# The weight stream of a decoder layer in DMAs of 3 MB instead of 2 MB

## The chip, the cores and the metric

The kernel runs on the 8 cores of one Trainium2 chip, all at once, each with its own inputs and its own columns of the output. The metric is the device time of one execution in microseconds (us), that of the slowest core. Before the change it is 446.36 us, the median of 3 runs (446.34 to 446.96).

## The reference, cut to what matters

One decoder layer on 256 tokens of width 2048: two attention branches that read one projection of the normed input, merged by sigmoid gates, an output projection, a residual, and a second gated term.

```
h    = RMSNorm(x)                                  # 256 x 2048
proj = h @ w_in                                    # split into q, k, v, gates of both branches
kc, vc = compress(nkc), compress(nvc)              # silu(blk @ w1) @ w2
o_nsa = nsa(q, kc, vc, ks, vs, kw, vw, gates) * silu(nz)
o_dsa = dsa(q, k, v, indexer)                 * silu(dz)
y = sigmoid(mg_nsa) * (o_nsa @ w_up_nsa) + sigmoid(mg_dsa) * (o_dsa @ w_up_dsa)
x = x + y @ w_out
x = x + (p @ w_ple_proj) * sigmoid(RMSNorm(x) @ w_ple_gate)
```

All is float32. Every weight is used once, so each core reads its share of the weights from HBM (the chip's large memory) once, some 147 MB, and multiplies it with a few rows that stay in SBUF (the core's own memory).

## The kernel before, in words

Two cores share 64 tokens, and each of them has one half of the columns. All weights are cut into chunks. A chunk is 128 partitions x 2048 float32: 8 KB in each partition, 1 MB in all. The chunks are numbered 0 to 142 in the order in which TensorE (PE) uses them, and stand in a ring of 12 slots in SBUF; chunk c goes into slot c % 12. The blocks that the text speaks of, with their chunk numbers:

| Block | Chunks | What PE does with a chunk |
|---|---|---|
| small, iq, nq | 0; 1 to 8; 9 to 16 | plain products, 8 matmuls a chunk (`own`, L887) |
| kc | 17 to 20 | a key block: 24 matmuls a chunk (`every`, L906 to L908) |
| nz, mg0 | 21 to 36 | plain |
| ks | 37 to 40 | a key block |
| c1, c2, dq | 41 to 48; 49 to 56 | compression (L922); plain |
| dk | 57 to 60 | a key block |
| dz | 61 to 68 | plain |
| kw | 69 to 72 | a key block |
| mg1, mg2, mg3 | 73 to 96 | plain, with the attention's steps between the chunks |
| un0 to ud1, out0, out1 | 97 to 112, 113 to 128 | plain; the end of the stream `in_w_stream` |
| ple, ga, gb | 129; 130 to 142 | plain, from other tensors, one DMA a chunk, as before |

In a key block ScalarE (ACT) first rounds the landed chunk into `w_hi` (L427) and VectorE (DVE) forms the rest in `w_lo` (L722), before PE can begin on the chunk.

One loop on SyncE's queue (SP, L294 to L300) issues all these DMAs in the order of the chunks. A DMA that brings n chunks from c on waits until its last slot is free, which is when `chunk_used`, the count of the chunks that PE is through with, has reached `c + n - 12`. So the DMA that brings chunks 84 and 85 is issued when PE has finished chunk 73. Nothing else holds back the DMAs; they queue on the same 16 DMA engines and run one after the other. A DMA's semaphore counts up when the whole of it has landed, so all its chunks become usable at the same time. PE waits in `chunk(c)` for the count that `LANDING` gives, ACT in `high_parts`.

Before, chunk 1 and chunk 128 come alone and the 126 chunks between in pairs, each pair a DMA of 2 MB. The host lays the stream out so that a partition's two chunks stand next to each other: one row of 16 KB a partition.

Of the kernel before, what the change touches and what calls it, by code (L numbers as in the profile page):

```python
# [25 lines left out]
P = 128  # L26
# [34 lines left out]
CHUNK = 4 * N  # L61

BLOCKS = [("small", 1), ("iq", 8), ("nq", 8), ("kc", 4), ("nz", 8), ("mg0", 8), ("ks", 4), ("c1", 4), ("c2", 4),
          ("dq", 8), ("dk", 4), ("dz", 8), ("kw", 4), ("mg1", 8), ("mg2", 8), ("mg3", 8),
          ("un0", 4), ("ud0", 4), ("un1", 4), ("ud1", 4), ("out0", 8), ("out1", 8), ("ple", 1), ("ga", 8), ("gb", 5)]
START, END = {}, {}
N_CHUNKS = 0
# [2 lines left out]
    N_CHUNKS += _n  # L70
N_COMMON = START["out0"] - 1
RING = 12
PAIRED = range(2, N_COMMON + 16, 2)
LOADS = [(c, 2 if c in PAIRED else 1) for c in range(N_CHUNKS) if c - 1 not in PAIRED]


def _landings():

    count, of = [0] * RING, {}
    for first, n in LOADS:  # L80
        count[first % RING] += 1
# [34 lines left out]
def build(nc, x_t, vec_d, p_t, w2_d, w_small, w_stream, w_gate, w_ple, out):  # L116
    ctx = ExitStack()

    def sb(name, shape, stack=None, dtype=F32):
        return (stack or ctx).enter_context(nc.sbuf_tensor(name, shape, dtype))  # L120
# [4 lines left out]
    with ctx:  # L125
        with ExitStack() as raw:
            ring = sb("ring", [P, RING, CHUNK], raw)
# [143 lines left out]
            return (TURN[name] + t) % NACC  # L271

        sources = {0: w_small}
        for c in range(1, 1 + N_COMMON + 16):
            at = (c - 1) * P * CHUNK
            n = 2 if c in PAIRED else 1
            if c - 1 not in PAIRED:
                sources[c] = w_stream[at:at + n * P * CHUNK].rearrange("(p n) -> p n", p=P)
        sources[START["ple"]] = w_ple[0]
        at = 0  # L280
        for name, (cols, kts) in GATES.items():
# [8 lines left out]
        @block.sync  # L290
        def _(sp):
            for c in range(2):
                sp.dma_start(hT[:, 8 * c:8 * c + 8, :], x_t[c].rearrange("p (k t) -> p k t", t=T)).then_inc(x_in[c], 16)
            for c, n in LOADS:  # L294
                if c + n > RING:

                    sp.wait_ge(chunk_used, c + n - RING)
                src, slot = sources[c], c % RING
                dst = ring[:, slot:slot + 2, :].rearrange("p c n -> p (c n)") if n == 2 else ring[:, slot, 0:src.shape[-1]]
                sp.dma_start(dst, src).then_inc(landed[slot], 16)  # L300

            for n, name, half in ((0, "ga", 0), (0, "ga", 1), (1, "gb", 0)):
                cols = GATES[name][0]
                sp.wait_ge(out_ready, n + 1)
                sp.dma_start(out[:, half * N + cols.start:half * N + cols.stop],
                             g_t[half * OWN:(half + 1) * OWN, cols]).then_inc(stored, 16)
            sp.wait_ge(stored, 64)
# [88 lines left out]
        def _(act):  # L396
# [177 lines left out]
            for name, (cols, _) in GATES.items():  # L574
                act.wait_ge(chunk_used, END[name])
                s.activation(g_t[:, cols], acc[bank_of(name)][:, 0:cols.stop - cols.start], ACT.Tanh, scale=half_rstd[:, 0:1]).then_inc(g_tanh, 1)
# [6 lines left out]
        def _(dve):  # L583
# [266 lines left out]
            for n, (cols, _) in enumerate(GATES.values()):  # L850
                dve.wait_ge(g_tanh, n + 1)
                v.scalar_tensor_tensor(out=g_t[:, cols], in0=g_t[:, cols], scalar=1.0, in1=ple[:, cols], op0=ALU.add,
                                       op1=ALU.mult).then_inc(g_step, 1)
                dve.wait_ge(g_step, n + 1)
                v.tensor_tensor(g_t[:, cols], g_t[:, cols], x2[:, 0, cols], ALU.add).then_inc(out_ready, 1)
# [308 lines left out]
CORES = 8  # L1164


def _paired_rows(chunks):

    chunks = np.ascontiguousarray(chunks)
    for c in PAIRED:  # L1170
        chunks[c - 1:c + 1] = chunks[c - 1:c + 1].transpose(1, 0, 2).reshape(2, P, CHUNK)
    return chunks.reshape(-1)


# [80 lines left out]
```

## Time and profile before

| | |
|---|---|
| median of the runs | 446.36 us |
| the profiled execution, its own time | 447.05 us |
| its span on the slowest core (core 7), first to last instruction | 445.3 us |
| spans of the eight cores | 440.9 to 445.3 us |
| PE busy, share of the span | 380.1 us, 85% |
| DVE, ACT, POOL busy | 111.1, 87.4, 18.7 us |
| read from HBM per core | 146.99 MB |
| mean rate over the span | 331 GB/s |

The profile is of one execution, 0.69 us slower than the median of the runs; 1.75 us of its time lie outside the span of core 7. A row of the windows view gives, for a stretch of the span, the busy time of each engine, then the clock granted to TensorE (1.00 is all of it), the mean busy share of the 16 DMA engines, and what they moved. "DMA to landing" is the time from the issue on SP's queue to the arrival of the last byte, the waiting behind earlier DMAs included.

### The profile page before, as it was taken

Reading aid. Unit: us, or ns where it says so; the run is one execution under the profiler, and the core shown is the slowest. Engines: PE = TensorE matmul, PEld = TensorE weight load, DVE = VectorE, ACT = ScalarE, POOL = GpSimd, SP = SyncE. Lnnn points to the kernel's source line nnn. Section 1 sums busy time; section 2 is a strip of 40 time slices with the busy share of each in tenths; the row PEclk is TensorE's granted clock in tenths of the full one; section 3 lists DMA queues with packets and bytes.
Section 4 is the critical chain, followed back from the end, with each engine's and each line's share of the span. In section 5 each row is a group of like instructions: output and inputs, shape, how many; then the busy total and the mean of one; then the engine's idle time right before and its main releaser. Section 6 shows DMA issues by size and latency. Waiting matters only on the chain.

```text
span 445.3 us, 4620 instructions; the slowest of 8 cores (440.9 to 445.3 us)
## 1 busy us (share of the span) xinstructions
PE 380.1 (85%) x1965; PEld 193.7 (43%) x1965; DVE 111.1 (25%) x231; ACT 87.4 (20%) x151; POOL 18.7 (4%) x49
## 2 busy tenths in 40 slices
PE   0599996999968996769999999999997768877856
PEld 0594333883315862128844863444432213222223
DVE  2924213580004410025214222313110101010101
ACT  2803114302104210123215313213310000000000
POOL 3001000104000010001010001000000000000010
PEclk9999898999898897998899899999999898869999
DMA  7999999999999999999999999999999999999994
GB/s 216 337 340 332 343 330 341 336 350 339 333 340 344 324 344 341 346 333 341 347 339 349 336 346 336 343 333 340 346 336 340 350 330 350 339 344 335 336 330 143
DMA packets 12581, 147.55 MB, mean 331 GB/s; under 512 B 1552, under 2 KB 1936, under 8 KB 3856
## 3 DMA queue, kind: packets, MB, share of 16 engines
q1 hardware_dynamic: 12048, 146.84, 97.4%
q10 hardware_dynamic: 512, 0.42, 0.4%
q8 instruction: 15, 0.25, 0.2%
q14 instruction: 6, 0.05, 0.0%
HBM read 146.99 MB, written 0.26 MB: 331 GB/s over the span
## 4 chain that ended last, share of the span: by engine, by line
PE 46%; DMA 39%; DVE 7%; issue 4%; ACT 4%; POOL 0%; DVEq 0%; ACTq 0%
DMA ring<-in_w_stream 32%; PE acc L887 18%; PE acc L906 7%; PE acc L908 7%; PE acc L907 7%; DMA ring<-in_w_gate 5%; PE acc L942 2%; DMA vec<-in_vec 2%; DVE w_lo L722 2%; PE aux_s L1059 2%; ACT prob L543 1%; DVE x_own L604 1%; ACT w_hi L427 1%; PE acc L922 1%; DVE sq_sum L613 1%
## 5 line engine op out<-in xcount | busy, mean ns | idle before, releaser
L887 PE MATMUL acc<-ring,h_own 128*64 128x512 f32 x576 | 137.9, 623 | 11.2 <-DMA ring<-in_w_stream 11.2
L887 PEld LDWEIGHTS acc<-ring,h_own 128*64 128x64 f32 x576 | 39.6, 142 | 88.9 <-issue 72.0
L906 PE MATMUL acc<-w_hi,hT_hi 128*128 128x512 f32 x128 | 53.9, 421 | 6.3 <-DVE w_lo L722 6.3
L908 PE MATMUL acc<-w_lo,hT_hi 128*128 128x512 f32 x128 | 53.4, 417 | 0.0
L907 PE MATMUL acc<-w_hi,hT_lo 128*128 128x512 f32 x128 | 53.2, 415 | 0.0
L722 DVE TENSOR_TENSOR w_lo<-ring,w_hi 128x2048 fp32r<-128x2048 f32 x16 | 36.6, 2291 | 61.8 <-ACT w_hi L427 61.8
L427 ACT ACTIVATE w_hi<-ring 128x2048 fp32r<-128x2048 f32 x16 | 30.6, 1915 | 60.8 <-DMA ring<-in_w_stream 30.9
L887 PE MATMUL acc<-ring,oT 128*64 128x512 f32 x128 | 33.3, 669 | 10.5 <-DMA ring<-in_w_stream 10.4
L887 PE MATMUL acc<-ring,yT 128*64 128x512 f32 x128 | 33.9, 676 | 8.0 <-DMA ring<-in_w_stream 8.0
L906 PEld LDWEIGHTS acc<-w_hi,hT_hi 128*128 128x128 f32 x128 | 26.2, 205 | 16.2 <-issue 9.7
L908 PEld LDWEIGHTS acc<-w_lo,hT_hi 128*128 128x128 f32 x128 | 26.1, 204 | 5.7
L907 PEld LDWEIGHTS acc<-w_hi,hT_lo 128*128 128x128 f32 x128 | 26.2, 204 | 5.4
L942 PE MATMUL acc<-ring,hT 128*128 128x64 f32 x64 | 14.2, 423 | 16.0 <-DMA ring<-in_w_small 15.9
L887 PEld LDWEIGHTS acc<-ring,oT 128*64 128x64 f32 x128 | 9.4, 150 | 32.9 <-issue 17.0
L887 PEld LDWEIGHTS acc<-ring,yT 128*64 128x64 f32 x128 | 9.7, 155 | 29.4 <-issue 17.3
L887 PE MATMUL acc<-ring,x2T 128*64 128x384 f32 (+1 forms) x128 | 16.2, 387 | 5.6 <-DMA ring<-in_w_gate 5.1
L942 PEld LDWEIGHTS acc<-ring,hT 128*128 128x128 f32 x64 | 13.8, 331 | 16.2 <-DMA ring<-in_w_small 15.9
L818 DVE SCALAR_TENSOR_TENSOR mg_t<-mg_t,acc 128x512 f32<-128x512 f32 x4 | 2.8, 688 | 43.7 <-PE acc L887 43.7
L887 PEld LDWEIGHTS acc<-ring,x2T 128*64 128x64 f32 x128 | 7.5, 136 | 13.9 <-DMA ring<-in_w_gate 7.6
L922 PE MATMUL acc<-ring,xf 128*32 128x256 f32 x128 | 8.7, 429 | 2.4 <-DMA ring<-in_w_stream 2.4
L405 ACT ACTIVATE yT<-aux_t 128x512 f32<-128x512 f32 x2 | 1.2, 597 | 47.8 <-PE aux_t L931 47.8
L829 DVE TENSOR_SCALAR x<-acc 128x512 f32<-128x512 f32 x2 | 1.4, 692 | 34.3 <-PE acc L887 34.3
(192 smaller groups left out, 240.3 us busy)
## 6 DMA issues: line engine op xcount, KB each, us to landing
ring<-in_w_stream SPq DMA_DIRECT2D x63, 2048.0 KB, 25.6
ring<-in_w_gate SPq DMA_DIRECT2D x8, 768.0 KB, 27.1
hT<-in_x_t SPq DMA_DIRECT2D x2, 1024.0 KB, 9.6
ring<-in_w_stream SPq DMA_DIRECT2D x2, 1024.0 KB, 23.5
ring<-in_w_gate SPq DMA_DIRECT2D x3, 512.0 KB, 24.0
ring<-in_w_ple SPq DMA_DIRECT2D x1, 1024.0 KB, 30.8
ring<-in_w_small SPq DMA_DIRECT2D x1, 832.0 KB, 14.3
ring<-in_w_gate SPq DMA_DIRECT2D x2, 256.0 KB, 20.8
```

Source lines behind the costliest of these rows:

```text
L427: s.activation(w_hi[:, i % HI, :], ring[:, c % RING, :], ACT.Copy).then_inc(w_rounded, 1)
L543: s.activation(prob[:, br, :], prob[:, br, :], ACT.Exp, bias=neg_mx[:, br:br + 1], accum_out=rowsum[:, br + 1 if br < 2 else 3:br + 2 if b ...
L604: v.scalar_tensor_tensor(out=x_own[:, kts, :], in0=src, scalar=one, in1=x_own[:, kts, :], op0=ALU.mult, op1=ALU.add).then_inc(x_picked if ...
L613: v.tensor_reduce(sq_sum[:, c, :], sq[:, c % 2, :].rearrange("p (k t) -> p t k", k=4), AXX, ALU.add).then_inc(sq_summed, 1)
L722: v.tensor_tensor(w_lo[:, slot, :], ring[:, slot, :], w_hi[:, i % HI, :].bitcast(F32), ALU.subtract).then_inc(w_split, 1)
L887: e = mm.matmul(o[half * OWN:(half + 1) * OWN, 0:width], src[:, kt, :], w[:, (2 * k + half) * width:(2 * k + half + 1) * width], start=(kt ...
L906: mm.matmul(o[t][:, :], high, w_hi[:, i % HI, cols], start=(kt == 0), stop=False)
L907: mm.matmul(o[t][:, :], low, w_hi[:, i % HI, cols], start=False, stop=False)
L908: e = mm.matmul(o[t][:, :], high, w_lo[:, slot, cols], start=False, stop=(kt == KD - 1))
L922: e = mm.matmul(o[tile * NBP:(tile + 1) * NBP, 0:HID], xf[:, kv, pos, :], w[:, k * HID:(k + 1) * HID], start=(pos < 4), stop=(pos >= CLEN ...
L942: mm.matmul(o[:, t * ID:(t + 1) * ID], hT[:, kt, t * P:(t + 1) * P], w[:, kt * SMALL:kt * SMALL + ID], start=(kt == 0), stop=(kt == KD - 1))
L1059: e = mm.matmul(aux[b][half * OWN:(half + 1) * OWN, out_cols], stationary[:, half * OWN:(half + 1) * OWN], moving[half], start=starts[0], ...
```

## The change

The stream's chunks come in threes: chunks 1 and 2 in one DMA of 2 MB, then 3 to 5, 6 to 8 and so on to 126 to 128 in 42 DMAs of 3 MB, with one row of 24 KB a partition. The host lays the stream out for it, and the loop on SP waits for `c + 3 - 12`. Twelve slots hold four such groups, so no group goes around the ring's end. Chunk 0 and chunks 129 to 142 are as they were.

```diff
-PAIRED = range(2, N_COMMON + 16, 2)
-LOADS = [(c, 2 if c in PAIRED else 1) for c in range(N_CHUNKS) if c - 1 not in PAIRED]
+GROUP = 3
+N_STREAM = N_COMMON + 16
+STREAM = [(c, min(GROUP - c % GROUP, N_STREAM + 1 - c)) for c in range(1, N_STREAM + 1) if c == 1 or c % GROUP == 0]
+LOADS = [(0, 1)] + STREAM + [(c, 1) for c in range(N_STREAM + 1, N_CHUNKS)]
...
-        for c in range(1, 1 + N_COMMON + 16):
+        for c, n in STREAM:
             at = (c - 1) * P * CHUNK
-            n = 2 if c in PAIRED else 1
-            if c - 1 not in PAIRED:
-                sources[c] = w_stream[at:at + n * P * CHUNK].rearrange("(p n) -> p n", p=P)
+            sources[c] = w_stream[at:at + n * P * CHUNK].rearrange("(p n) -> p n", p=P)
...
-                dst = ring[:, slot:slot + 2, :].rearrange("p c n -> p (c n)") if n == 2 else ring[:, slot, 0:src.shape[-1]]
+                dst = ring[:, slot:slot + n, :].rearrange("p c n -> p (c n)") if n > 1 else ring[:, slot, 0:src.shape[-1]]
...
-    for c in PAIRED:
-        chunks[c - 1:c + 1] = chunks[c - 1:c + 1].transpose(1, 0, 2).reshape(2, P, CHUNK)
+    for c, n in STREAM:
+        chunks[c - 1:c - 1 + n] = chunks[c - 1:c - 1 + n].transpose(1, 0, 2).reshape(n, P, CHUNK)
```

SP's instructions at the start and through the stream, before (a row's numbers are partitions x elements of a DMA, then how many follow one another):

```order
L300 DMA ring<-in_w_small 128x1664
L300 DMA ring<-in_w_stream 128x2048
L300 DMA ring<-in_w_stream 128x4096 x5
L300 DMA ring<-in_w_stream 128x4096 [waits chunk_used] x58
L300 DMA ring<-in_w_stream 128x2048 [waits chunk_used]
L300 DMA ring<-in_w_ple 128x2048 [waits chunk_used]
L300 DMA ring<-in_w_gate 128x1536 [waits chunk_used] x8
```

And the same place now:

```order
L300 DMA ring<-in_w_small 128x1664
L300 DMA ring<-in_w_stream 128x4096
L300 DMA ring<-in_w_stream 128x6144 x3
L300 DMA ring<-in_w_stream 128x6144 [waits chunk_used] x39
L300 DMA ring<-in_w_ple 128x2048 [waits chunk_used]
L300 DMA ring<-in_w_gate 128x1536 [waits chunk_used] x8
```

The 65 DMAs of the stream have become 43, and 39 of them wait for freed slots where 59 did. The instructions of the other engines are the same and in the same order; only the counts that they wait for on the landing semaphores differ.

## Rows read from the trace of the kernel before

**Rows 1.** The page: span, DMA busy tenths and rate in 40 slices, and totals.
```profile
span 445.3 us, 4620 instructions; the slowest of 8 cores (440.9 to 445.3 us)
...
DMA  7999999999999999999999999999999999999994
GB/s 216 337 340 332 343 330 341 336 350 339 333 340 344 324 344 341 346 333 341 347 339 349 336 346 336 343 333 340 346 336 340 350 330 350 339 344 335 336 330 143
DMA packets 12581, 147.55 MB, mean 331 GB/s; under 512 B 1552, under 2 KB 1936, under 8 KB 3856
```

**Rows 2.** Spans and granted clocks: the slowest core and one of the faster die.
```profile
core 0: 441.9 us, clock 0.942
...
core 7: 445.3 us, clock 0.936
```

**Rows 3.** The page's DMA issues: form, count, KB each, median us to landing.
```profile
ring<-in_w_stream SPq DMA_DIRECT2D x63, 2048.0 KB, 25.6
```

**Rows 4.** Waits of core 7: engine, line, released by: us in total, times, longest.
```profile
SPq L300 <- PE acc L887: 279.5, 61, 32.2
...
PE acc L887 <- DMA ring<-in_w_stream: 29.6, 17, 3.2
```

**Rows 5.** Windows of core 7: busy us of engines, PE clock, DMA share, GB/s.
```profile
14.00:20.00 6.00, 4.05 (x19) 4.06 (x20) 5.79 (x10) 4.70 (x9) 0.00 (x0) 1.00 1.04 351
...
300.00:400.00 100.00, 83.93 (x425) 29.68 (x420) 12.95 (x47) 9.39 (x30) 0.00 (x0) 0.90 1.00 341
422.00:432.00 10.00, 6.50 (x38) 2.32 (x34) 0.10 (x1) 0.17 (x1) 1.15 (x4) 1.00 1.00 337
436.00:442.00 6.00, 5.43 (x72) 3.75 (x68) 1.11 (x2) 0.76 (x2) 0.00 (x0) 1.00 0.44 150
```

**Rows 6.** Line 300 from 95 to 340 us: its issues, and from issue to landing.
```profile
L300 SPq DMA_DIRECT2D ring<-in_w_stream x41: 327/328/328, 102.2 to 337.4; - x41
...
DMA to landing us min/median/max: 15.6/23.1/34.0
```

**Rows 7.** Line 300, four issues each by itself: when, and its landing.
```profile
L300 SPq DMA_DIRECT2D ring<-in_w_stream x1: 328/328/328, 168.2 to 168.2; - x1
...
DMA to landing us min/median/max: 33.0/33.0/33.0
...
L300 SPq DMA_DIRECT2D ring<-in_w_stream x1: 328/328/328, 247.3 to 247.3; - x1
...
DMA to landing us min/median/max: 22.5/22.5/22.5
...
L300 SPq DMA_DIRECT2D ring<-in_w_stream x1: 328/328/328, 258.9 to 258.9; - x1
...
DMA to landing us min/median/max: 16.5/16.5/16.5
...
L300 SPq DMA_DIRECT2D ring<-in_w_stream x1: 328/328/328, 266.3 to 266.3; - x1
...
DMA to landing us min/median/max: 15.6/15.6/15.6
```

**Rows 8.** The chain that ended last, where dk starts: start, us, what.
```profile
166.09 29.15 DMA ring<-in_w_stream
195.26 1.92 ACT w_hi L427
197.21 2.30 DVE w_lo L722
```

**Rows 9.** Windows of dk with dz, and of kw, on core 7.
```profile
199.60:241.00 41.40, 41.36 (x170) 25.63 (x170) 13.48 (x11) 13.06 (x13) 2.60 (x5) 0.89 1.00 342
241.00:264.40 23.40, 23.40 (x100) 19.05 (x99) 7.05 (x4) 5.11 (x4) 0.00 (x0) 0.93 1.00 341
```

**Rows 10.** The chain's out1 after its last wait; the output stores' (L305) landing.
```profile
410.81 5.39 PE acc L887 x24
...
DMA to landing us min/median/max: 1.8/2.2/2.2
```

More of the change, by code:

```diff
@@ L1164, with _grouped_rows @@
 CORES = 8
-def _paired_rows(chunks):
+def _grouped_rows(chunks):
     chunks = np.ascontiguousarray(chunks)
-    for c in PAIRED:
-        chunks[c - 1:c + 1] = chunks[c - 1:c + 1].transpose(1, 0, 2).reshape(2, P, CHUNK)
+    for c, n in STREAM:
+        chunks[c - 1:c - 1 + n] = chunks[c - 1:c - 1 + n].transpose(1, 0, 2).reshape(n, P, CHUNK)
     return chunks.reshape(-1)
@@ L1222 @@
             "x_t": np.ascontiguousarray(xt.reshape(2, P, 8 * T)), "gains": gains, "w_small": np.ascontiguousarray(small),
-            "w_stream": _paired_rows(np.concatenate([parts[name] for name, _ in BLOCKS if name in parts]
+            "w_stream": _grouped_rows(np.concatenate([parts[name] for name, _ in BLOCKS if name in parts]
                                                     + [_chunks(wo[:, own], 2), _chunks(wo[:, other], 2)], axis=0)),
```

## The prediction

> **What bounds the kernel now.** I read the page's slices first. From the second to the next to last of the 40, each DMA digit is 9 and the rate stays between 324 and 350 GB/s [rows 1]. The windows say it more sharply: over 100 us the 16 DMA engines have a busy share of 1.00 at 341 GB/s [rows 5]. The waits come next. SP's queue waits 279.5 us for PE to free slots at plain chunks alone, and PE waits for landings in its turn [rows 4]. One might take this for a ring in which each side holds up the other, so the question is whether the DMA queue ever runs empty. It does not: the middle one of the 63 DMAs of 2 MB takes 25.6 us from issue to landing [rows 3], and of the 41 issues between 102.2 and 337.4 us the shortest takes 15.6 us from issue to landing [rows 6]. A transfer of 2 MB alone needs 2.097 MB / 341 GB/s = 6.15 us, so even that one stood some 9.4 us behind others. SP's waits therefore cost nothing, and PE's waits are the slack of an engine that is faster than the stream. The kernel's time is the bytes over the rate, with a head of some us (the rate is lower in the first slice) and a tail behind the last landing. PE matters in one way only: if it frees slots so late that the queue empties.
>
> **The change part by part.**
>
> *Rate.* The bytes are the same. What changes is the length of a row, 24 KB for 16 KB. If shorter rows cost something, the gate weights (rows of 6 KB) show it: 337 GB/s in 422 to 432 us, beside 341 in the stream, 1.2% less [rows 5]. A megabyte is 171 rows at 6 KB, 64 at 16 KB and 43 at 24 KB. If 107 fewer rows bring 1.2%, 21 fewer bring 0.24%. The stream is 134.2 MB, at 341 GB/s 394 us, so that is -0.9 us. The row on the other side is 14 to 20 us, with rows of 6.5 and 8 KB: 351 GB/s, 2.9% more than at 16 KB [rows 5]. If 64 fewer rows a megabyte cost 2.9%, 21 fewer cost 1.0%, +3.8 us. Both windows are short, and single slices of the steady stream scatter by as much as either effect [rows 1], so I take 0, the value of the long row, and keep -0.9 and +3.8 for the range. I double the lower end to -1.9, since one 10 us window is little to go by.
>
> The Trainium skill ("DMA: Bandwidth & Descriptors", section Bandwidth) has a rule in favour of size: one transfer costs about 2 us plus its bytes over 436 GB/s, so 1 MB alone runs at 341 GB/s and 16 MB at 425. Taken as it stands it would give back 2 us for each of 22 DMAs that go, 44 us. The trace does not agree for a queue that is kept full: with 2 MB pieces the engines' share is 1.00, and no time is left between pieces for such a cost [rows 5]. The skill's "HBM Reference", section Access, says why more is not to be had: with both cores of a pair streaming, each gets about 358 GB/s. The 341 of the trace is 5% under that.
>
> *Issues.* 22 DMAs less on SP. An issue takes 0.33 us [rows 6] on a queue that otherwise waits: 0.
>
> *Later landings.* The first chunk of a group now lands with its third, up to two chunks (2 x 3.07 us) later than its own bytes. Where PE is ahead of the stream this makes it wait, without any effect on the DMAs. It counts where a key block begins and PE then works without a pause until slots are short. That place is dk. Before, its first chunk (57) landed with 56 at 195.2 (166.09 + 29.15), and ACT and DVE needed 1.92 and 2.30 us, so that PE began at 199.6 [rows 8]. Now 57 comes with 58 and 59. The pair 58, 59 was issued at 168.2 and took 33.0 us, so the group lands at 201.2, 6.0 us later [rows 7]. From 199.6 to 264.4, through dk, dz and kw, PE was busy 64.76 of 64.80 us [rows 9]: there is no pause in which to win the 6 us back, and each slot of these blocks comes free 6 us later. At kc the first chunk is the last of its group (15 to 17) and nothing moves. At ks it is 3 us, absorbed by the light blocks c1 and c2 behind it. At kw (69 to 71) the late landing is hidden by the lateness that PE has already.
>
> *Coarser refills.* A group of three waits for one more freed slot. Both effects add up around 265 to 275 us. Before, chunks 82 and 83 were issued at 258.9, when PE was through with chunk 71, and 84 and 85 at 266.3, with chunk 73 [rows 7]. Now:
>
> - group 81 to 83 is issued when chunk 71 is done, at 258.9 + 6.0 = 264.9. The queue before it ends with chunk 80. The pair 80, 81 landed at 247.3 + 22.5 = 269.8, so chunk 80 is in at 269.8 - 3.1 = 266.7. Left in the queue: 1.8 us.
> - group 84 to 86 is issued when chunk 74 is done: 266.3 + 1.7 for a plain chunk at full clock + 6.0 = 274.0. Chunk 83 is in at 258.9 + 16.5 = 275.4. Left: 1.4 us.
>
> Before, the thinnest place had 9.4 us. From issue to landing the thinnest would now be 1.4 + 9.2 (3.146 MB at 341) = 10.6 us. How long after an issue the first data moves no row shows by itself; the smallest stores land 1.8 us after theirs, transfer included [rows 10], which bounds it. With about 1.5 us the queue is just not empty; with 1.8 it stands still for 0 and 0.4 us. I put 0.2 us in the sum, and 0 and 0.8 for the range.
>
> The landing is that of the slowest of 16 engines; others are ahead. At the end of the kernel this shows: between 436 and 442 us the share is 0.44, so that an average engine is idle for 3.4 of the last 6 us [rows 5]. Engines that are ahead by some 3 us run out of work at the two refills, for up to 3.4 + 1.5 - 1.4 = 3.5 us. For the slowest engine that costs nothing as such; if the others' idle bandwidth goes to it or to the neighbour core, it is even won back. I take 0.2 us of it, with ends of -1 and +3.5.
>
> *The end.* 126 to 128 land together. Before, the last long PE piece of out1 began at 410.8 and took 5.39 us for three chunks [rows 10]; now the three start at about 413.6, when 128 lands, 2.8 us later. Behind it come the gate chunks, during which PE is busy 6.50 of 10 us [rows 5]; 2.8 us are won back in some 8 us, well before the last chunks at 440. Cost 0; if the cover were missing, 2.8 us.
>
> *Sum.* The profiled execution: 447.05 + 0 + 0.2 + 0.2 = 447.45 us. It ran 0.69 above the median of the runs, so against the median 446.36 + 0.4 = 446.8 us. What a measurement of this kernel can tell from no change is 0.2%, 0.9 us: this counts as the same.
>
> **The rivals.**
>
> *The queue runs dry (slower).* Place: SP's wait at the groups from 69 to 95. Mechanism: PE holds back slots for the key blocks, SP has one slot more to wait for, and the DMA engines stand. For it: the margins of 1.8 and 1.4 us above, and the groups around them, 3 to 4 us, of which any slower PE stretch takes its part; the slow die's cores set the time [rows 2]. Against it: an issue needs to be only 1.5 us early. It decides when PE is more than 0.3 us later at 265 us than I have it. Each microsecond beyond stands once at the thinnest refill, since a pause in the stream also gives PE the time back. At 2 us of further lateness, with the fast engines' 3.5 us half lost, it is 1.5 to 3.5 us: 447.9 to 449.9, say 448.8.
>
> *Longer rows are slower (slower).* The 351 GB/s of the short rows is the sign for it. +3.8 us: 450.2.
>
> *Longer rows are faster.* The 337 GB/s of the 6 KB rows is the sign for it. -0.9 to -1.9 us, with a little less for the refills: 444.8. Against it: the steady rate is the same in all parts of the stream, and short rows were faster once.
>
> *PE becomes the bound at the end.* It would be 2.8 us, 449.2, if the gate chunks left it no slack; the 3.5 us of idle PE in 10 speak against it.
>
> **How the numbers follow.** The forecast (no change that can be told, 446.8) has 0.46. Dry queue 0.22, slower rows 0.07, the end 0.03: 0.32 for slower. Faster rows, or engines that are kept closer together by the refills, 0.22. The forecast's own range is 445.5 to 447.3. To hold 8 in 10 it has to reach into both sides: 444.4 (-1.9) and 449.6, which takes in most of the dry queue and leaves out most of the slower rows.
>
> **What the changed profile would show.** Right: the DMA share stays at 1.00 and the rate at 338 to 343 GB/s in the stream's windows; the shortest time from issue to landing of a group falls from 15.6 to 10 to 12 us, at the issues around 265 and 274; dk's first split starts near 201.3; out1 ends near 419.0 and the last chunk is done near 441.8 as before. Wrong: a share below 0.97 around 265 to 280 us and a landing within 9.5 us of its issue (dry queue), or a rate that has moved by over 0.5% in a window where PE is waiting (rows' length), or a last gate chunk that PE, not a landing, holds up.

## The result: 0.7% slower

The kernel after takes 450.36 us (median of 4 runs, 449.6 to 451.6), the kernel before beside it 446.66 us: a ratio of 1.0073, with a 95% interval of 1.0050 to 1.0096. By the ratio that is 3.3 us slower (3.7 between the medians), where no change that can be told was forecast and 449.6 was the upper end. Ratios here and below leave out runs in which one half of the chip was disturbed; a median quoted beside one can include them.

The page after, for its slowest core, which is now core 3 (the span, then the 40 slices of 11.2 us each):

```profile
span 448.9 us, 4598 instructions; the slowest of 8 cores (442.9 to 448.9 us)
...
PEclk9999887688888888886999999999999898989999
DMA  7999999995999999999989999999999999999995
GB/s 215 328 342 348 337 326 346 346 335 184 301 339 335 353 341 341 346 339 353 348 313 323 335 352 337 332 340 352 344 347 344 332 353 339 346 352 341 327 338 196
DMA packets 9412, 147.54 MB, mean 329 GB/s; under 512 B 1200, under 2 KB 1584, under 8 KB 3504
```

The packets have fallen from 12581 to 9412 and the bytes are the same [rows 1], so the change does what it says. But there is a hole in the DMA row that was not there: slice 10 has a 5 and 184 GB/s, the next 301. That is the stretch from 101 to 112 us. Later there is a weaker one, an 8 and 313 to 323 GB/s in slices 21 and 22, 224 to 247 us. Outside the holes the rate is no lower than before; from 300 to 400 us it is a little higher, 345 against 341 [rows 5]. And the PE clock is 8 where it was mostly 9. The windows view of core 3 after (columns as in rows 5) shows the hole itself:

```profile
98.00:102.00 4.00, 4.00 (x17) 3.32 (x16) 3.79 (x11) 0.00 (x0) 0.00 (x0) 0.81 1.01 352
102.00:104.00 2.00, 2.00 (x9) 1.69 (x8) 1.86 (x7) 0.00 (x0) 0.00 (x0) 0.81 0.65 270
104.00:106.00 2.00, 2.00 (x9) 1.64 (x9) 1.86 (x7) 0.00 (x0) 0.00 (x0) 0.81 0.12 49
106.00:108.00 2.00, 2.00 (x12) 1.51 (x12) 1.76 (x6) 0.06 (x1) 0.00 (x0) 0.81 0.00 0
108.00:110.00 2.00, 2.00 (x10) 0.55 (x10) 0.00 (x0) 1.69 (x3) 0.00 (x0) 0.81 0.57 172
...
300.00:400.00 100.00, 82.10 (x452) 31.12 (x450) 13.07 (x49) 9.84 (x32) 0.00 (x0) 0.96 1.00 345
```

From 104 to 108 us the DMA engines have next to nothing to do, while PE is busy all the time. The issues of line 300 say why (core 3 after, stretches with a single issue each: when, and its landing):

```profile
L300 SPq DMA_DIRECT2D ring<-in_w_stream x1: 328/328/328, 88.0 to 88.0; - x1
...
DMA to landing us min/median/max: 18.6/18.6/18.6
...
L300 SPq DMA_DIRECT2D ring<-in_w_stream x1: 328/328/328, 107.4 to 107.4; - x1
...
DMA to landing us min/median/max: 13.2/13.2/13.2
```

The group 27 to 29 was issued at 88.0, when PE was through with chunk 17, and landed at 106.6 (88.0 + 18.6). It was the last one in the queue. The next, 30 to 32, waits for chunk 20, the last of the key block kc, and could only be issued at 107.4. It landed 13.2 us later, 4.0 us more than its own 9.2 us, and these 4 us are not waiting in a queue: the queue was empty. The engines did not stop together either. By the shares above, the average engine was idle for 0.7 us of the first 2 us window, 1.8 of the second, 2.0 of the third and 0.9 of the fourth, 5.4 us in all, although the landing is counted only 0.8 us before the issue. In windows of half a microsecond on this core nothing is moved from 105.5 to 109.5: the engines stop about 1 us before the landing is counted, and start about 2 us after the issue. (A row of 24 KB occupies one engine for some 1.1 us at this rate, so these edges are no sharper than that.)

### The profile page after: what moved, and what is told of

Its sections match the earlier page's. It is cut to its first block, busy times and chain, and to the rows that moved or that the text cites. A ratio compares the mean times of both kernels' runs of the same rounds, so it can differ in the third digit from the quotient of the medians.

```text
span 448.9 us, 4598 instructions; the slowest of 8 cores (442.9 to 448.9 us)
## 1 busy us (share of the span) xinstructions
PE 386.9 (86%) x1965; PEld 198.8 (44%) x1965; DVE 111.0 (25%) x231; ACT 87.0 (19%) x151; POOL 18.6 (4%) x49
## 2 busy tenths in 40 slices
DMA packets 9412, 147.54 MB, mean 329 GB/s; under 512 B 1200, under 2 KB 1584, under 8 KB 3504
## 4 chain that ended last, share of the span: by engine, by line
PE 48%; DMA 41%; DVE 3%; ACT 3%; issue 3%; POOL 0%; SPq 0%; DVEq 0%; ACTq 0%
DMA ring<-in_w_stream 33%; PE acc L887 16%; PE acc L906 8%; PE acc L908 7%; PE acc L907 7%; DMA ring<-in_w_gate 5%; DMA ring<-in_w_small 3%; PE acc L942 3%; PE acc L922 2%; DVE w_lo L722 2%; PE aux_s L1059 1%; ACT w_hi L427 1%; ACT prob L543 1%; PE acc L949 1%; PE aux_t L957 1%
## 5 line engine op out<-in xcount | busy, mean ns | idle before, releaser
L887 PE MATMUL acc<-ring,h_own 128*64 128x512 f32 x576 | 145.3, 653 | 5.0 <-DMA ring<-in_w_stream 4.9
L887 PEld LDWEIGHTS acc<-ring,h_own 128*64 128x64 f32 x576 | 41.2, 146 | 87.2 <-issue 78.3
L906 PE MATMUL acc<-w_hi,hT_hi 128*128 128x512 f32 x128 | 55.5, 433 | 9.5 <-DVE w_lo L722 9.5
L908 PE MATMUL acc<-w_lo,hT_hi 128*128 128x512 f32 x128 | 54.5, 426 | 0.0
L907 PE MATMUL acc<-w_hi,hT_lo 128*128 128x512 f32 x128 | 54.4, 425 | 0.0
L887 PE MATMUL acc<-ring,yT 128*64 128x512 f32 x128 | 31.0, 627 | 12.0 <-DMA ring<-in_w_stream 12.0
L887 PE MATMUL acc<-ring,oT 128*64 128x512 f32 x128 | 31.8, 649 | 10.1 <-DMA ring<-in_w_stream 10.1
L906 PEld LDWEIGHTS acc<-w_hi,hT_hi 128*128 128x128 f32 x128 | 27.1, 212 | 19.2 <-issue 13.4
L907 PEld LDWEIGHTS acc<-w_hi,hT_lo 128*128 128x128 f32 x128 | 27.2, 213 | 5.7
L908 PEld LDWEIGHTS acc<-w_lo,hT_hi 128*128 128x128 f32 x128 | 27.0, 211 | 5.9
## 6 DMA issues: line engine op xcount, KB each, us to landing
ring<-in_w_gate SPq DMA_DIRECT2D x2, 256.0 KB, 19.3
```

The source lines that it names most:

```text
L887: e = mm.matmul(o[half * OWN:(half + 1) * OWN, 0:width], src[:, kt, :], w[:, (2 * k + half) * width:(2 * k + half + 1) * width], start=(kt ...
L906: mm.matmul(o[t][:, :], high, w_hi[:, i % HI, cols], start=(kt == 0), stop=False)
L907: mm.matmul(o[t][:, :], low, w_hi[:, i % HI, cols], start=False, stop=False)
L908: e = mm.matmul(o[t][:, :], high, w_lo[:, slot, cols], start=False, stop=(kt == KD - 1))
```

## The experiments

In the texts on record, theory A is the dry queue, B that rows of 24 KB are moved more slowly, C that the lower clock belongs to the chip, D that the longer rows are moved faster.

### The kernel before on such a chip

The first profile of before has mean clocks of 0.935 to 0.958, the kernel after 0.88 to 0.91. So the unchanged kernel was profiled again.

> The kernel before, unchanged, for its profile beside the next ones on the same chip. If the low TensorE clock is the chip's (theory C): mean clocks near 0.91, PE through with chunk 20 some 2 to 5 us later than the 99.8 of the first profile, and still no dip of the DMA share, as its refill at that place asks only for chunk 19. If the clock is the change's: clocks of 0.94 to 0.96 as in the first profile.

It took 445.5 us, with clocks of 0.911 to 0.923; each of the 17 runs of before beside it has a mean over its cores of 0.91 to 0.92. The profile that the prediction was made from is the exception. Windows of core 7 in the new profile of before, around the place of the hole, and the issues of line 300 between 84 and 112 us:

```profile
86.00:102.00 16.00, 16.00 (x62) 13.30 (x62) 10.75 (x22) 2.35 (x2) 0.00 (x0) 0.81 1.00 343
102.00:110.00 8.00, 8.00 (x34) 3.58 (x34) 2.21 (x8) 1.75 (x3) 0.00 (x0) 0.81 1.00 332
...
DMA to landing us min/median/max: 11.7/14.1/21.8
```

The DMA share is 1.00: on core 7 the pairs do not run dry here. But the shortest way from issue to landing is 11.7 us, of which 6.15 are the transfer itself: 5.5 us of queue, where the first profile had 15.6 - 6.15 = 9.4 at its thinnest [rows 6], and at another place. TensorE was granted 0.81 through kc. Core 3 of the same profile is nearer still to the edge. Its pair 30, 31, which waits for chunk 19, and its windows behind it:

```profile
L300 SPq DMA_DIRECT2D ring<-in_w_stream x1: 327/327/327, 98.3 to 98.3; - x1
...
DMA to landing us min/median/max: 11.5/11.5/11.5
...
104.00:106.00 2.00, 2.00 (x11) 1.09 (x11) 1.08 (x3) 0.82 (x2) 0.00 (x0) 0.81 1.05 344
106.00:108.00 2.00, 2.00 (x10) 0.67 (x8) 0.00 (x0) 0.94 (x2) 0.00 (x0) 0.81 0.85 303
108.00:110.00 2.00, 2.00 (x10) 0.65 (x8) 0.00 (x0) 0.00 (x0) 0.00 (x0) 0.81 0.85 188
```

The next pair lands 10.3 us after its issue, and the share is already below 1.00. So the kernel before was at the edge, and the profile on the faster clock did not show it. The lower clock is not the change's in its larger part, as before has it too on each chip used from here on. The change adds a little (0.89 to 0.91 for before's 0.91 to 0.92, same chip), and the next runs tell which part of it: with the late landings alone the mean over the cores is 0.87 to 0.89, with the coarser waits alone it stays at 0.91. Why late landings lower it is not shown.

### Which part of the change does it

Three kernels keep the 2 MB pairs with their 16 KB rows and take over the waits of the threes: SP's, the landings', or both.

```diff
                 if c + n > RING:
-                    sp.wait_ge(chunk_used, c + n - RING)
+                last = 3 * (c // 3) + 2 if 1 <= c <= N_COMMON + 16 else c + n - 1
+                last = max(last, c + n - 1)
+                if last + 1 > RING:
+                    sp.wait_ge(chunk_used, last + 1 - RING)
```

> As before, only SP waits for one more freed slot at each pair that begins with a chunk divisible by 6. Landings are as before. Theory A with the refill as its main part: 1 to 3 us slower than before, a dip of the DMA share near 100 to 120 us. Theory A with the late landings as its main part: within 0.9 us of before. Theory B: as before, 446.4 to 446.9.

Measured: 449.09 us, 1.0070 (1.0047 to 1.0094). Two windows of its slowest core, core 0, with the dip where theory A has it, and then one of core 5:

```profile
100.00:110.00 10.00, 10.00 (x41) 5.49 (x41) 4.52 (x15) 1.76 (x3) 0.00 (x0) 0.81 0.60 203
110.00:120.00 10.00, 10.00 (x44) 3.64 (x42) 0.00 (x0) 1.12 (x2) 5.42 (x8) 0.81 0.99 293
...
104.00:108.00 4.00, 4.00 (x19) 1.26 (x19) 0.31 (x1) 1.75 (x3) 0.00 (x0) 0.81 0.54 188
```

One more freed slot at every third pair is enough to lose 3.1 us, with not a byte moved differently. Core 5 shows that a queue need not be empty for that: its pair 30, 31 was issued at 103.8, 2.0 us before the pair ahead of it landed at 105.8, and the average engine still stood for 1.8 of the 4 us shown.

```diff
-    return of
+    return {c: of[min(3 * (c // 3) + 2, N_COMMON + 16)] if 1 <= c <= N_COMMON + 16 else of[c] for c in of}
```

> As before, only every chunk of the stream counts as landed when the last chunk of its group of three has; SP's waits are those of before. If the late landings alone slow PE so much that the queue runs dry: 1 to 3 us slower. If they need the coarser refill beside them: within 0.9 us of before, with dk starting some 6 us later on PE and a mean clock below before's, since PE works in longer bursts with longer pauses.

Measured: 450.52 us, 1.0093 (1.0072 to 1.0115), with DMA shares of 0.77 and 0.73 in the same two windows of core 1. So late landings do not need the coarser refill beside them. But this kernel delays more than the threes: where a group's last chunk is the first of a pair, it counts as landed only with that pair, one chunk later. PE is through with chunk 17 at 88.9 us here (mean of the eight cores, read from SP's next issue), against 84.2 in the second profile of before and 86.3 after. So the 0.93% shows that late landings can do it; their part in the threes is smaller by that measure, and no run gives it.

> The pairs of before (2 MB DMAs, rows of 16 KB), but with the waits of the threes: SP waits for one more freed slot at each pair that begins with a chunk divisible by 6 (30 and 31 among them), and every chunk of the stream counts as landed only when the last chunk of its group of three has. Theory A (the DMA queue runs dry at the coarse refills because PE is late): as slow as the threes, 449.5 to 450.5 us, with a stretch of low DMA share between 100 and 120 us and a group around chunk 30 that lands late. Theory B (rows of 24 KB are moved more slowly): no slower than before, 446.4 to 446.9, no low share. Theory C (the lower TensorE clock of the run after is the chip's or the moment's and carries the loss): mean clock near 0.90 here and in before alike.

Measured: 454.44 us, 1.0173 (1.0148 to 1.0198). The windows of its slowest core have shares of 0.29 and 0.84. The dry queue is there, and the two parts, 0.70% + 0.93%, add up to the 1.73% within the intervals. It is also 3 to 4 us worse than the threes themselves. Part of that may be the extra chunk of delay; how much these runs do not say. It was the first sign that the 24 KB rows give something back.

### The threes again, and where they lose

> The changed kernel, unchanged. Theory A: 1.005 to 1.010 of before, with 3 to 6 us of idle DMA between 100 and 120 us on every core. Theory D (rows of 24 KB are moved a little faster, and this gives back part of the dry stretch): between 300 and 410 us a chunk takes 3.06 us here and 3.08 in the kernel before, 0.5 to 1% less; theory B has it the other way round.

Measured: 1.0102 (1.0063 to 1.0141). Windows of 4 us from 104 on, of core 0, the slowest, and then of core 3:

```profile
core 0: us, PE busy (x) PEld busy (x) DVE busy (x) ACT busy (x) POOL busy (x), PEclk, DMA share, GB/s
...
104.00:108.00 4.00, 4.00 (x19) 2.34 (x20) 2.20 (x8) 1.61 (x3) 0.00 (x0) 0.81 0.06 18
108.00:112.00 4.00, 4.00 (x18) 1.23 (x16) 0.00 (x0) 0.15 (x1) 0.00 (x0) 0.81 1.05 356
112.00:116.00 4.00, 4.00 (x20) 1.71 (x18) 0.00 (x0) 1.12 (x2) 1.79 (x3) 0.81 1.01 307
...
core 3: us, PE busy (x) PEld busy (x) DVE busy (x) ACT busy (x) POOL busy (x), PEclk, DMA share, GB/s
...
104.00:108.00 4.00, 4.00 (x17) 1.29 (x17) 0.36 (x1) 1.76 (x3) 0.00 (x0) 0.81 0.84 295
108.00:112.00 4.00, 4.00 (x22) 1.71 (x18) 0.00 (x0) 0.47 (x1) 0.00 (x0) 0.81 1.05 436
```

This is something I had only half in view. The cores run dry at about the same time, but not equally long. Core 3, where the group 30 to 32 was issued at 103.9, moves 436 GB/s from 108 to 112; core 0, where it was issued at 105.9, has 356 there. The spans differ in the same sense:

```profile
core 0: 449.0 us, clock 0.896
core 1: 444.7 us, clock 0.902
core 2: 447.8 us, clock 0.895
core 3: 442.8 us, clock 0.904
```

In the profile of before on the same chip the eight spans lie between 441.1 and 443.7; here between 442.8 and 449.0. Their mean rises from 442.5 to 445.2, by 2.7 us, and the slowest by 5.3. Over the undisturbed runs beside them it is 2.5 us for the mean span and 4.4 for the slowest core (442.9 to 445.4 and 444.7 to 449.1). A time is that of the slowest core, so unevenness adds to the idle time. The Trainium skill ("HBM Reference", section Specifications (TRN2)) describes a share that could cause it: the two cores of a pair split one memory's bandwidth, some 358 GB/s each, and a core streaming alone gets about 425. The trace agrees with two such levels, 436 after the restart and some 343 in the steady stream. That the fast core took it from a partner is not shown: which cores form a pair stands in no view, and the windows of two cores count from each one's own start.

Three kernels mix group sizes by chunk range, with one line changed. That of the first of them:

```diff
-STREAM = [(c, min(GROUP - c % GROUP, N_STREAM + 1 - c)) for c in range(1, N_STREAM + 1) if c == 1 or c % GROUP == 0]
+STREAM = [(c, n) for lo, hi, n in ((1, 3, 2), (3, 12, 3), (12, 36, 2), (36, 129, 3)) for c in range(lo, hi, n)]
```

> The threes, but chunks 12 to 35 (around the key block kc) come in pairs as before, with the pairs' waits and landings. Theory A with its place at kc: no dry stretch between 100 and 120 us, the loss gone but for 1 to 2 us around 220 to 280 us, 0.998 to 1.003 of before. With theory D besides: 0.993 to 1.000. Theory B: still slower by two thirds or more of the 3 us.

Measured: 1.0054 (1.0034 to 1.0074). The hole at 100 to 110 us is gone (share 0.98 on its slowest core), but not the whole loss.

> Threes up to chunk 56 and from 96 on, with kc among them; chunk 57 alone and pairs from 58 to 95, as in the mixed kernel, from which it differs only in that 12 to 35 come in threes. Theory A with kc as the main place: 1.003 to 1.008, 3 to 5 us of idle DMA between 100 and 120 us and none around 220 us. If dk and kw are the main place: below 1.003.

Measured: 1.0058 (1.0043 to 1.0074), the hole at kc is there (share 0.44 from 100 to 110 us on its slowest core).

> Threes only where PE is in time for the refills (chunks 3 to 11, 36 to 56, 96 to 128); chunk 57, the first of dk, alone; pairs elsewhere (12 to 35, 58 to 95). Theory A alone: no dry stretch, 0.998 to 1.002 of before. With theory D besides: half of the stream gains 0.5 to 1%, 1 to 2 us, 0.995 to 0.998. Theory B: 1.002 to 1.006.

Measured: 1.0004 (0.9992 to 1.0016). So kc is worth about 0.5% and the later blocks dk to mg1, with nothing but the threes left in them, about 0.5% too: two places, each half of the loss. The mixed kernel avoids the second and most of the first (on its slowest core shares of 0.89 and 0.93 from 100 to 120 us are left, at 311 and 292 GB/s), and is level with before. It shows no gain from its threes either.

### Is it PE's lateness?

Two kernels leave out the products with `hT_lo` (L907) in the key blocks, once with threes and once with pairs, so that PE frees the slots sooner.

```diff
                             mm.matmul(o[t][:, :], high, w_hi[:, i % HI, cols], start=(kt == 0), stop=False)
-                            mm.matmul(o[t][:, :], low, w_hi[:, i % HI, cols], start=False, stop=False)
```

> The threes, but the key blocks leave out the products with hT_lo (L907), one third of their matmuls, so that PE frees the slots of kc, dk and kw some 2 us a chunk earlier; all DMAs, waits and rows are those of the change. Theory A (PE's lateness at the key blocks empties the queue): no dry stretch between 100 and 120 us, share 1.00 throughout, and the time within 0.3% of the pairs with the same cut. Theory B (24 KB rows or 3 MB DMAs are slower in themselves): 0.5 to 1% above the pairs with the same cut. Theory D (they are faster): 0.3 to 0.8% below it, with 345 GB/s between 300 and 400 us against 343.

> The kernel before with the same cut (no products with hT_lo in the key blocks). All theories: as the stream bounds it and the queue was full anyway, within 0.3% of before, 445.5 to 447. It is the yardstick for the light threes.

Measured: light threes 444.07 us, 0.9946 (0.9929 to 0.9963); light pairs 445.46 us, 0.9983 (0.9970 to 0.9995), both against the full kernel before. Core 0 of the light threes, the hole's place:

```profile
100.00:108.00 8.00, 8.00 (x36) 2.96 (x34) 2.12 (x7) 1.59 (x3) 1.47 (x3) 0.81 1.00 347
```

The share is 1.00 where the full threes had 0.36 on the same core number, at the same clock of 0.81. With the same DMAs, rows and waits, and only PE earlier, the loss is gone: theory A is shown, and B falls. What is left is a gain: the light threes are 0.37% faster than the light pairs by the ratios (0.16 to 0.58), 1.4 us between the medians. That fits theory D, at the small end, but not by the sign that was set for it: from 300 to 400 us both light kernels move 344 GB/s.

### Rows or DMAs?

> Every chunk of the stream in a DMA of its own, 1 MB with rows of 8 KB; each is issued as soon as its one slot is free. Theory A alone: the queue is never dry and the rate is the same, 0.998 to 1.002 of before, smaller core-to-core differences. Theory D (longer rows are faster): 1.003 to 1.010. Theory B: 0.99 to 0.998.

Measured (`GROUP = 1`): 449.09 us, 1.0055 (1.0038 to 1.0073), and no hole anywhere.

> The kernel before with its 2 MB DMAs, issued and awaited as before, but each DMA moves two rows of 8 KB a partition instead of one of 16 KB (the stream is laid out as for single chunks). If the length of a row sets the rate: as slow as the singles, 1.004 to 1.007, and 339.5 GB/s from 300 to 400 us. If the number of DMAs does: 0.998 to 1.002 and 342.5 to 343.5 GB/s.

```diff
-            sources[c] = w_stream[at:at + n * P * CHUNK].rearrange("(p n) -> p n", p=P)
+            sources[c] = w_stream[at:at + n * P * CHUNK].rearrange("(c p n) -> p c n", c=n, p=P)
...
-                dst = ring[:, slot:slot + 2, :].rearrange("p c n -> p (c n)")
+                dst = ring[:, slot:slot + 2, :]
```

Measured: 449.37 us, 1.0065 (1.0045 to 1.0085). Its number of DMAs is that of before, its rows are those of the singles, and so is its time. So between 8 and 16 KB it is the length of a row that sets the rate, not the number of DMAs. That the same holds from 16 to 24 KB is read by analogy: no run had 3 MB DMAs with shorter rows. Core 0 from 300 to 400 us with rows of 24 KB (the threes again), 16 KB (before, again) and 8 KB (the pairs with short rows):

```profile
300.00:400.00 100.00, 83.16 (x446) 31.28 (x444) 13.08 (x49) 9.84 (x32) 0.00 (x0) 0.93 1.00 346
```
```profile
300.00:400.00 100.00, 77.93 (x411) 27.65 (x407) 11.45 (x34) 6.43 (x19) 0.00 (x0) 0.97 1.00 344
```
```profile
300.00:400.00 100.00, 77.96 (x405) 27.37 (x403) 10.75 (x33) 6.51 (x20) 0.00 (x0) 0.95 1.00 341
```

346, 344 and 341 GB/s, all at a DMA share of 1.00. The means of all eight cores in this window say the same: 345.0 in the threes again, 342.6 in the second profile of before, 339.3 with the short rows. (The light pairs, with 343.9, are as fast here as the light threes with 344.0; that is not explained.) An engine moves 520 rows of the stream in pairs, 1024 in singles and 344 in threes. As an estimate, the singles' +0.55% is 2.5 us over 504 rows, 4.9 ns a row; the light threes' -1.4 us over 176 rows are 8 ns, with an interval that holds 5.

### Can both be had?

> Threes where PE is in time, and finer DMAs only at the places that ran dry or made a key block start late: chunk 18, 30 to 35, 57, 69 to 74 and 81 to 86 alone, 19 with 20 and 58 with 59. If the dry stretch is gone and the gain of the long rows stays: 0.996 to 0.999 of before, idle DMA under 1 us. If the few 1 MB DMAs or the changes of size cost what the threes give: 0.999 to 1.003.

Measured: 447.21 us, 1.0016 (0.9997 to 1.0036). It is not better than before. Its slowest core has no hole at kc (share 0.97 from 100 to 110 us), but from 130 to 200 us this:

```profile
130.00:200.00 70.00, 67.05 (x352) 35.65 (x350) 13.18 (x12) 14.94 (x18) 1.93 (x4) 0.80 0.98 328
```

The threes after have 344 GB/s in that window, with a share of 1.00. The mixed kernel shows the same thing weaker (336, share 0.99). In both, finer DMAs at kc are followed by threes at ks: PE may be late again at ks, where the refill is coarse. That reading is only argued; no run tried ks by itself. It is not all of it either: a share of 0.98 takes 2% off the rate, and 328 is 5% below 344. And from 300 to 400 us, where this kernel has nothing but threes, its eight cores move 342 GB/s on average, against 345 in the threes again. Where the gain of the long rows went here stays open. A ring of 15 slots, which would give each refill three more chunks of queue, does not fit into SBUF beside the other buffers. No version here beats the kernel before.

## Why the prediction was wrong

**The bound.** That the stream bounds the kernel and that SP's waits cost nothing as long as the queue is full was right, and so was the mechanism by which the threes can lose: one slot more to wait for, on top of landings that make PE late. I had it as a rival, with 0.22, at a thinnest place of 1.4 us. It was missed as the forecast for the reasons that follow.

**The place.** "At kc the first chunk is the last of its group and nothing moves." This was the step that failed most, and with it the place of the refill: the two refills worked out were at 265 to 275 us, and that of group 30 to 32, which has to wait for the last chunk of kc, was not. Chunk 17 does land as before. But chunk 15, which is now in its group, landed at 70.2 us, where PE in the second profile of before took it up at about 67.7 without waiting. PE does a round of the indexer behind it, for which ACT has to work before it may round chunk 17. ACT in the kernel before on the low clock (core 7), then after (core 3):

```profile
71.19 1.09 ACT L489 ACTIVATE rel<-aux_s 128x512 f32<-128x512 f32 x2 [4.51 <-PE aux_s L970]
72.16 1.91 ACT L427 ACTIVATE w_hi<-ring 128x2048 fp32r<-128x2048 f32 x1
75.56 1.91 ACT L427 ACTIVATE w_hi<-ring 128x2048 fp32r<-128x2048 f32 x1 [1.49 <-DMA ring<-in_w_stream]
```
```profile
73.88 1.09 ACT L489 ACTIVATE rel<-aux_s 128x512 f32<-128x512 f32 x2 [6.31 <-PE aux_s L970]
74.85 1.91 ACT L427 ACTIVATE w_hi<-ring 128x2048 fp32r<-128x2048 f32 x1
79.53 1.91 ACT L427 ACTIVATE w_hi<-ring 128x2048 fp32r<-128x2048 f32 x1 [2.77 <-DMA ring<-in_w_stream]
```

The key block starts 2.7 us later, and its second chunk, 18, is rounded 4.0 us later, as it now comes with 20. These are two different cores; over all eight, PE is through with chunk 17 2.1 us later in this profile, and 1.6 in the threes again. I had followed the landing of the block's first chunk only, not what stands ahead of it on ACT, nor its second chunk.

**The slack was read from one profile.** The 15.6 us of [rows 6] come from a profile in which core 7 had a clock of 0.91 from 42 to 206 us. In the second profile of before it had 0.81 there. PE is later at kc, and the thinnest queue is there. A coarser refill waits for one key chunk more, chunk 20 for chunks 30 to 32. At 0.81 its 24 matmuls start 0.26 us apart, 6.3 us in all (0.23 apart in the first profile, 5.5 us). On core 3, where the pair 30, 31 had 11.5 - 6.15 = 5.4 us of queue before it, that alone empties it. On core 7 the same pair, issued at 97.6, had 14.4 - 6.15 = 8.3, and the later start of PE takes the rest. In the first profile it had 19.3 - 6.15 = 13.2, of which some 8 would have been left. [Rows 2] showed clocks of 0.936 and 0.942; the slack should have been worked out for a slower PE also.

**What an empty queue costs.** I put 0.2 us for the restart and 0.2 for the engines that are ahead, with 3.5 us as their end. At kc the average engine stood 5.4 us, although the group was issued only 0.8 us after the last landing: this is the term that was most mis-sized. Its upper end, 3.5 us, was nearer; the value was not. An issue 1.5 us ahead of the last landing was to be early enough, and core 5 of the coarse waits lost 2.6 us (0.8 from 100 to 104, at a share of 0.81, and 1.8 from 104 to 108) with one 2.0 us ahead. I had also kept it as possible that idle bandwidth is won back. The mean span rose by 2.5 us and the slowest by 4.4, so the slowest core won nothing.

**dk and the groups at 265 to 275 us.** dk's first rounding starts at 204.7 on core 3, 9.5 us after the 195.3 of [rows 8]. My 6.0 us would be the larger part of that; the rest, which I put down to the earlier hole, was not separated. There is a real loss after kc (kc repaired leaves 1.0054), but not at the two refills that were worked out. Line 300 on core 3 after, 255 to 290 us, and the window where its share does fall:

```profile
L300 SPq DMA_DIRECT2D ring<-in_w_stream x3: 328/328/328, 266.1 to 282.5; - x3
...
DMA to landing us min/median/max: 12.8/14.2/16.3
...
222.00:230.00 8.00, 8.00 (x38) 6.30 (x37) 2.29 (x1) 2.69 (x3) 0.00 (x0) 1.00 0.88 335
```

The two issues came at 266.1 and 275.2, close to the 264.9 and 274.0 forecast, and landed 12.8 and 14.2 us later; the share was 1.01 from 262 to 270 and 0.99 from 270 to 278. That is above the 10.6 I had worked out, perhaps since the hole before it had given PE its time back. The loss is around another issue, at 228.8, which also took 12.8 us. 12.8 looks harmless by the mark of 9.5 us that I had set for a dry queue. The mark was wrong: the share fell to 0.88 with a landing of 12.8 us, and to nothing at kc with one of 13.2.

**Rate.** I took 0 between -1.9 and +3.8 us. The runs show -1.4 us (light threes against light pairs). The gate weights' 337 GB/s pointed the right way; the 351 of the first window, a 6 us stretch at the start, pointed the wrong way. This term has the other sign than the result and hides part of the loss. Where the prediction cites the Trainium skill ("DMA: Bandwidth & Descriptors") it joins two of its figures that do not follow from each other: by 2 us plus the bytes over 436 GB/s, 1 MB would take 4.4 us, 238 GB/s (an estimate from that page's fit), while 341 GB/s is a row of its table of measurements. Neither entered the sum.

**The end.** The chain after shows out1's last three chunks begin at 417.3 and PE wait for gate chunks again later:

```profile
417.30 5.39 PE acc L887 x24
422.69 0.02 issue
422.71 20.70 DMA ring<-in_w_gate
443.41 0.04 issue
443.45 2.00 PE acc L887 x32
```

From 443.4 on it is as before: a landing, 2.0 us of PE, and the output. The late end of out1 cost nothing, as forecast. The issues cost nothing either.

## What to carry to other kernels

When a ring feeds a stream that bounds the kernel, the price of a coarser transfer is one more slot to wait for at the place where the consumer is slowest; read the time from issue to landing, less the transfer itself, at each such place and on every core, and do it again for a consumer at the lower clock. When a group lands as one, follow every chunk in it that some other engine has to work for before the heavy block, not only the block's own first chunk. Count an empty queue at several microseconds, not at the difference between the last landing and the next issue, and expect the slowest core to lose more than the mean: here 4.4 us for 2.5.

## What the runs showed of the hardware

- Row length costs a little even when all DMA engines have a share of 1.00: 8 KB rows are 0.55 to 0.65% slower than 16 KB rows (singles; pairs with short rows), and DMAs of 3 MB with 24 KB rows 0.37% faster (light threes against light pairs). By estimate that is some 5 to 8 ns for each row that an engine moves. With rows of 8 KB the number of DMAs (65 or 128) made no difference that can be told.
- After the dry stretch a core moved 436 GB/s over 4 us (the threes again, core 3, 108 to 112 us), against 341 to 346 in the steady stream.
- The mean clock granted to TensorE was 0.80 to 0.81 from 42 to 206 us in the profile after and in the second one of before, and 0.91 over the same stretch in one, the profile that the prediction was made from.
- A DMA issued 0.8 us after the last landing left the average DMA engine idle for 5.4 us (after, core 3); one issued 2.0 us before the last landing still for 2.6 us (coarse waits, core 5).
